# Eight weight loads per stage as whole half rows, a ring of four v rows with spare u buffers, a third weight half chunk kept, and diagonals and weights computed earlier

**Trace summary.** The page is one execution under the profiler, slowest core; times in us unless marked ns, Lnnn a source line. Parts: engine busy times, 40 slices in busy tenths (PEclk is TensorE's granted clock), DMA queues, the critical chain, the costliest instruction groups (busy, mean ns, idle before and its releaser), DMA issues.

```text
span 3117.5 us, 32793 instructions
## 1 busy us (share of the span) xinstructions
PE 2839.3 (91%) x11360; PEld 1701.1 (55%) x11360; DVE 1906.9 (61%) x4102; ACT 860.9 (28%) x2130; POOL 1262.6 (41%) x1159
## 2 busy tenths in 40 slices
PE   8789888898888998968878998999999999999998
PEld 4334333343333443423323677998676775986675
DVE  4576756767557676656653335564675774763674
ACT  3232212222122221212211232222342442231342
POOL 1287766877857778676773002332000000000000
PEclk9999999999999899999999999999999999999999
DMA  6899999999999999999997537575553653444561
GB/s 215 309 370 405 405 405 406 402 403 405 399 403 398 399 406 393 401 392 408 409 409 261 172 122 165 143 174 153 177 202 108 230 203 104 150 143 174 169 203 68
DMA packets 434112, 878.01 MB, mean 282 GB/s; under 512 B 54347, under 2 KB 218987, under 8 KB 433820
## 3 DMA queue, kind: packets, MB, share of 16 engines
q0 software_dynamic: 150112, 547.27, 44.7%
q1 hardware_dynamic: 280752, 328.32, 32.2%
q10 hardware_dynamic: 3084, 0.31, 0.1%
HBM read 874.66 MB, written 1.16 MB: 281 GB/s over the span
## 4 chain that ended last, share of the span: by engine, by line
PE 56%; DMA 20%; POOL 12%; issue 5%; DVE 4%; ACT 3%; SPq 1%; POOLq 0%; DVEq 0%; ACTq 0%
DMA arena<-in_peer_v,arena 16%; PE pb L1417 13%; PE pb L1319 9%; PE pb L1780 6%; POOL arena L3991 6%; PE pb L1499 5%; POOL arena L3978 5%; PE pb L811 5%; PE pb L1653 5%; DMA arena<-in_peer_u,arena 4%; PE pb L1469 2%; PE pb L1650 2%; PE pb L720 2%; ACT arena L3656 2%; PE pb L1333 1%
## 5 line engine op out<-in xcount | busy, mean ns | idle before, releaser
L1319 PE MATMUL pb<-arena,hT 128*128 128x512 f32 x2016 | 969.6, 614 | 201.9 <-DMA arena<-in_peer_v,arena 176.5
L1319 PEld LDWEIGHTS pb<-arena,hT 128*128 128x128 f32 x2016 | 365.4, 193 | 732.8 <-issue 650.0
L2497 DVE CUSTOM_DVE_ANT_0 arena<-arena,xn 128x1024 f32<-128x1024 f32 x410 | 507.7, 1240 | 343.3 <-DMA arena<-in_peer_u,arena 342.3
L3991 POOL DMA_INDIRECT arena<-in_peer_v,arena x512 | 564.5, 1103 | 229.2 <-issue 117.0
L3978 POOL DMA_INDIRECT arena<-in_peer_u,arena x512 | 544.6, 1064 | 196.9 <-issue 145.5
L3901 POOL TENSOR_TENSOR st<-st,mhalf 128x1 f32<-128x1 f32 (+1 forms) x46 | 33.5, 728 | 1204.2 <-DVE st L1990 897.3
L811 PE MATMUL pb<-arena,hT 128*128 128x512 f32 x752 | 344.2, 600 | 7.7 <-ACT arena L3291 2.8
L1417 PE MATMUL pb<-arena 128*128 128x256 f32 x1280 | 285.3, 380 | 4.5 <-ACT arena L3622 3.3
L1417 PEld LDWEIGHTS pb<-arena 128*128 128x128 f32 x1280 | 242.7, 190 | 42.2 <-issue 9.2
L811 PEld LDWEIGHTS pb<-arena,hT 128*128 128x128 f32 x752 | 140.5, 191 | 175.9 <-issue 163.2
L1417 PE MATMUL pb<-arena,hT 128*128 128x256 f32 x960 | 221.2, 381 | 2.1 <-ACT hT L3217 2.1
(11 more groups left out here) (420 smaller groups left out, 3601.0 us busy)
## 6 DMA issues: line engine op xcount, KB each, us to landing
arena<-in_w_in SPq DMA_DIRECT2D x48, 1024.0 KB, 11.9
arena<-in_ffn_w_gate SPq DMA_DIRECT2D x44, 1024.0 KB, 5.5
arena<-in_ffn_w_up SPq DMA_DIRECT2D x44, 1024.0 KB, 8.1
arena<-in_ffn_w_down SPq DMA_DIRECT2D x44, 1024.0 KB, 10.1
arena<-in_attn_w_in SPq DMA_DIRECT2D x72, 512.0 KB, 7.0
arena<-in_ret_w_in SPq DMA_DIRECT2D x16, 2048.0 KB, 8.1
arena<-in_peer_w_q SPq DMA_DIRECT2D x28, 1024.0 KB, 11.7
arena<-in_w_out SPq DMA_DIRECT2D x16, 1024.0 KB, 11.7
```

The lines of the kernel that those rows point to most:

```text
L1319: ins = nc.tensor.matmul(pb[:, 2 * t + half, :], diag[:, n % DIAGS, :], vrow[:, n % RING_V, half * CH:(half + 1) * CH], start=n % PICKS == ...
L2497: V.tensor_tensor_reduce(out=row, in0=row, in1=xn[:, n // PICKS % NT, :] if n < first else pflat[:, 0:D], scale=1.0, scalar=0.0, op0=ALU.m ...
L3991: G.indirect_dma_start(out=vrow[:, n % RING_V, :], out_offset=None, in_=table_v, in_offset=bass.IndirectOffsetOnAxis(ap=eid[:, u % 4, k:k ...
```

**Starting point.**

| what | before |
|---|---|
| median of 3 runs | 3126.06 us (3119.24 to 3126.21) |
| the profiled execution: time, span | 3119.3 us, 3117.5 us |
| TensorE, VectorE, ScalarE, GpSimd busy | 91%, 61%, 28%, 41% of the span |
| bytes moved | 878.01 MB, of which gathers (q0) 547.27 MB |
| DMA rate, 500 to 1500 us | 401 GB/s mean, busy share 1.02 to 1.04 |
| the last `v` row of the first block has landed | at about 1683 us |

**Reference program.**

```python
def peer(xn, w_q, keys1, keys2, u, v):
    q = (xt @ w_q).reshape(T, PEER_HEADS, 2, PEER_HALF)
    ...                     # product-key top 16 of 16384 experts: experts, gates
    def block(args):        # blocks of 128 tokens
        xb, eb, gb = args
        ub = jnp.take(u, eb, axis=0)                  # (128 tokens, 128 picks, 1024)
        hb = jax.nn.gelu(jnp.einsum('tkd,td->tk', ub, xb), approximate=False)
        vb = jnp.take(v, eb, axis=0)
        return jnp.einsum('tk,tkd->td', gb * hb, vb)

for i in range(DEPTH):      # DEPTH = 2; the first block
    proj = rmsnorm(x, norm_mix[i]) @ w_in[i]          # 1024 x 3088
    ...                                               # attention, convolution, gated linear attention
    x = x + mixed @ w_out[i]                          # 1024 x 1024
    x = x + peer(rmsnorm(x, norm_ffn[i]), peer_w_q[i], ...)   # w_q: 1024 x 2048
```

**Modification.**

- The `v` ring has four buffers in place of six; the two that are freed hold a third kept half chunk, (`q`, 2, 1), which a layer's second tile then no longer loads.
- `v` rows 500 to 505 (six of the last sixteen) are gathered into the six `u` buffers once the last `u` rows in them have been used.
- In stages 1 to 3 the first two chunks of the projection and the output matrix are loaded as pieces of 256 inputs by 1024 outputs (4 KB a row) in place of 512 by 512 (2 KB a row); TensorE uses such a piece for two PSUM banks in turn.
- The slots of the pieces around these move by a few picks.
- VectorE makes a head's weights before the first dot of the next head (it was after the second), and the reciprocal of the softmax sum after the fifteenth dot of the head itself.
- `LAG_V` goes from 18 to 19, `LAG_DIAG` from 19 to 16, `LAG_SUM` from 21 to 19.

```diff
@@ -48,7 +48,7 @@
 NKEY = 128
 TOPK = 16
 RING = 6
-RING_V = 6
+RING_V = 4
 EARLY = 4
 DIAGS = 8
 
...
@@ -168,7 +168,7 @@
 BANKED = 26
 PICKS = PH * TOPK
 SHARED = STAGES * PICKS - TOPK
-LAG_V, LAG_DIAG, LAG_SUM = 18, 19, 21
+LAG_V, LAG_DIAG, LAG_SUM = 19, 16, 19
 
 
 EVEN = (2, 3, 4, 5, 6, 7, 8, 9)
...
@@ -187,28 +187,45 @@
     i, h = divmod(u - 1, PH)
     return ROUTE_STEPS[(0, 1, 1, 2)[i]][h]
...
+def in_u_row(n):
+
+    return SHARED + RING_V <= n < SHARED + RING_V + RING
+
+
+def u_turn(n):
+
+    return STAGES * PICKS + n - SHARED - RING_V
+
+
+def v_turn(n):
+
+    return n if n < SHARED + RING_V else n - RING
+
+
 HALF = KD // 2 * CH
 NHALF = 3
 IN_ORDER = (4, 0, 1, 5, 2, 3)
-KEPT = (("q", 3, 1), ("q", 3, 0),)
+KEPT = (("q", 3, 1), ("q", 3, 0), ("q", 2, 1))
...
+        def v_place(n):
+
+            return urow[:, u_turn(n) % RING, :] if in_u_row(n) else vrow[:, v_turn(n) % RING_V, :]
+
         kept_place = [arena[:, NHALF * HALF:2 * SLOT]]
         score = part(PH, 2, NKEY)
         rs2 = part(2, NKEY)
@@ -357,6 +379,7 @@
         bT = part(2, P)
         zc = part(2, P + 2)
         stt = part(NCH, SEQ)
+        kept_place.append(part(HALF))
         kept_place.append(part(HALF))
         sgr = part(GH, GDV)
         zg, lg, cb, eb, qb, kd = (part(P) for _ in range(6))
...
@@ -815,6 +838,22 @@
                     if between is not None:
                         between(k)
                 held[0] = after
+                return ins
+
+            def wide_piece(outs, piece, first, last):
+
+                n = halves.n
+                halves.add(1)
+                s = n % NHALF
+                pe.wait_ge(h_ready[s], 16 * (n // NHALF + 1))
+                wk = wh[:, s, :].rearrange("p (k c n) -> p k c n", k=2, c=2)
+                for k in range(2):
+                    for c in range(2):
+                        ins = nc.tensor.matmul(outs[c], h1[:, 2 * piece + k, :], wk[:, k, c, :],
+                                               start=first and k == 0, stop=last and k == 1)
+                        if k == 0 and c == 0:
+                            free_half(ins)
+                held[0] = h_free[s]
                 return ins
 
             def awake(n):
...
@@ -1170,14 +1209,16 @@
                 yield "trg"
                 pe.wait_ge(took[0], acted(i, "p4"))
                 transposes("gT", [proj[:, 1792 + b * P:1792 + (b + 1) * P] for b in range(2)])
-                yield from chunk(0, "p0")
-
-                def decayed_keys():
-                    yield "kdn"
-                    pe.wait_ge(dve_pe, from_dve.add(1))
-                    transposes("kdT", [kd[:]])
-
-                yield from chunk(1, "p1", decayed_keys)
+                pair = []
+                for n, name in enumerate(("p0a", "p0b", "p1a", "p1b")):
+                    yield name
+                    if n == 0:
+                        pair = [act_bank("p0"), act_bank("p1")]
+                    ins = wide_piece(pair, n, n == 0, n == 3)
+                ins.then_inc(filled[0], 2)
+                yield "kdn"
+                pe.wait_ge(dve_pe, from_dve.add(1))
+                transposes("kdT", [kd[:]])
                 yield "c0"
                 contractions(0)
 
...
@@ -1254,8 +1295,8 @@
                     if c == 0:
                         pe.wait_ge(dve_pe, from_dve.add(1))
                         pe.wait_ge(took[0], acted(i, "ogT"))
-                    outs.append(dve_bank())
-                    half_chunk(outs[c], 1, first=1)
+                        outs = [dve_bank(), dve_bank()]
+                    wide_piece(outs, 2 + c, c == 0, False)
                     yield f"{('av', 'pv')[c]}3"
                     (weighted, attended)[c](3)
                 yield "trO"
@@ -1265,7 +1306,8 @@
                     yield f"o{c}a"
                     if c == 0:
                         pe.wait_ge(took[0], acted(i, "oT"))
-                    half_chunk(outs[c], 0, first=1).then_inc(filled[1], 1)
+                    ins = wide_piece(outs, c, False, c == 1)
+                ins.then_inc(filled[1], 2)
 
                 yield "hT2"
                 tile_to_hT(t, ("xT0", "xT1"))
...
@@ -1314,10 +1356,13 @@
                 if n % PICKS == 0:
                     pe.wait_ge(maps_read, (i + 1) * QH)
                 pe.wait_ge(diag_ready, n + 1)
-                pe.wait_ge(v_ready[n % RING_V], 16 * (n // RING_V + 1))
+                if in_u_row(n):
+                    pe.wait_ge(u_ready[u_turn(n) % RING], 16 * (u_turn(n) // RING + 1))
+                else:
+                    pe.wait_ge(v_ready[v_turn(n) % RING_V], 16 * (v_turn(n) // RING_V + 1))
                 for half in range(1 if n >= SHARED else 2):
                     ins = nc.tensor.matmul(pb[:, 2 * t + half, :], diag[:, n % DIAGS, :],
-                                           vrow[:, n % RING_V, half * CH:(half + 1) * CH],
+                                           v_place(n)[:, half * CH:(half + 1) * CH],
                                            start=n % PICKS == 0, stop=(n + 1) % PICKS == 0 or half == 1 and n + 1 == SHARED)
                 ins.then_inc(v_used, 1)
 
...
@@ -2561,11 +2606,11 @@
                 heads = STAGES * PH
                 for n in range(STAGES * PICKS):
                     u, k = divmod(n, TOPK)
+                    if k == 0 and u:
+                        weight(u - 1)
                     dot(n)
-                    if k == 0 and u:
-                        share(u - 1)
-                    if k == 1 and u:
-                        weight(u - 1)
+                    if k == TOPK - 2:
+                        share(u)
                     if 1 < u + 1 < heads:
                         if k == 0:
                             chosen = route(u + 1)
@@ -2574,14 +2619,16 @@
                     mixers.upto(n)
                     if n == PICKS * (STAGES - 1) + DVE_AT["xupd"]:
                         added(STAGES - 2)
-                share(heads - 1)
                 weight(heads - 1)
                 dve.wait_ge(wgt_ready, heads)
                 for n in range(SHARED, STAGES * PICKS):
-                    dve.wait_ge(v_ready[n % RING_V], 16 * (n // RING_V + 1))
+                    if in_u_row(n):
+                        dve.wait_ge(u_ready[u_turn(n) % RING], 16 * (u_turn(n) // RING + 1))
+                    else:
+                        dve.wait_ge(v_ready[v_turn(n) % RING_V], 16 * (v_turn(n) // RING_V + 1))
                     if n > SHARED:
                         dve.wait_ge(v_added, n - SHARED)
-                    V.scalar_tensor_tensor(out=x[:, NT - 1, CH:D], in0=vrow[:, n % RING_V, CH:D],
+                    V.scalar_tensor_tensor(out=x[:, NT - 1, CH:D], in0=v_place(n)[:, CH:D],
                                            scalar=wgt[:, (heads - 1) % 4, n % TOPK:n % TOPK + 1], in1=x[:, NT - 1, CH:D],
                                            op0=ALU.mult, op1=ALU.add).then_inc(v_added, 1)
                 dve.wait_ge(v_added, TOPK)
...
@@ -3455,15 +3502,15 @@
                 exponentials_of_decays()
                 yield "trg"
                 taken(gT[:, :, :], blocks(2))
-                yield "p0b"
-                copied(0)
                 for c in range(2):
                     yield f"decay{c}"
                     decays(c)
+                yield "p0b"
+                copied(0)
+                yield "p1b"
+                copied(1)
                 yield "kdn"
                 taken(kdn[:], wide(P))
-                yield "p1b"
-                copied(1)
                 yield "trq"
                 queries_turned()
                 yield "p5b"
...
@@ -3984,14 +4031,21 @@
                 u, k = divmod(n, TOPK)
                 if n == 0:
                     pool.wait_ge(toep_stored, 16)
-                if n >= RING_V:
-                    pool.wait_ge(v_used, n - RING_V + 1)
-                if n - RING_V >= SHARED:
-                    pool.wait_ge(v_added, n - RING_V - SHARED + 1)
+                if in_u_row(n):
+                    pool.wait_ge(u_used, u_turn(n) - RING + 1)
+                    ready = u_ready[u_turn(n) % RING]
+                else:
+                    m = v_turn(n)
+                    before = m - RING_V + (RING if m >= SHARED + 2 * RING_V else 0)
+                    if before >= 0:
+                        pool.wait_ge(v_used, before + 1)
+                    if before >= SHARED:
+                        pool.wait_ge(v_added, before - SHARED + 1)
+                    ready = v_ready[m % RING_V]
                 G.indirect_dma_start(
-                    out=vrow[:, n % RING_V, :], out_offset=None, in_=table_v,
+                    out=v_place(n), out_offset=None, in_=table_v,
                     in_offset=bass.IndirectOffsetOnAxis(ap=eid[:, u % 4, k:k + 1], axis=0)
-                ).then_inc(v_ready[n % RING_V], 16)
+                ).then_inc(ready, 16)
 
             def first_block():
                 mixers = Strewn(stage, early, POOL_AT)
...
@@ -4085,6 +4139,14 @@
```

(17 more changed lines are left out.)

**Forecast.** The prediction took the first block to be bound by its 16 DMA engines. Its terms, 5.2 + 2 + 4.8 + 2 = 14 us, all on the path, gave 3112 us, range 3096 to 3130 us.

**Effect.** New time over old: 1.0332, so slower.

The changed kernel takes 3226.64 us (median of 6 runs, 3213.59 to 3232.87), the kernel before 3121.3 us (median of 6). The ratio is 1.0332, with a 95% interval of 1.032 to 1.0344: 3.3% slower, some 104 us. The profiled execution has a span of 3211.7 us against 3117.5 us. Nearly all of the 94 us between them lies in the first block: VectorE's last addition of that block (the sums of the last `v` rows to `x`) starts at 1777.48 us in place of 1684.19 us.

A forecast was written before the change was run, and what follows sets the result against it.

The forecast's parts named there:

- the first block is bound by its DMA: First block, 500 to 1500 us: 16 DMA engines set the pace at 401 GB/s; TensorE's and VectorE's own work hardly counts.
- The step that failed: First block, v ring: earlier diagonals and weights cut lag in a buffer from three picks to none, so four buffers suffice.
- The rival that was written down: First block: TensorE falls behind, GpSimd's 83.7 us of waits double, 30 us empties the queue: 3144 us; slower had chance 0.15.
- The gains: First block: fewer weight loads 5.2, wide rows 2, spare buffers 4.8 and fewer GpSimd waits 2, together 14 us.
- the 5.2 us: Weight loads: third kept half chunk loaded once per layer, two loads of 1024 KB vanish, 2.1 MB at 401 GB/s.
- The 2 us for wide rows: Weight loads: 24 pieces in rows of 4 KB move faster over 25.2 MB; at most 3.3 us, 2 taken.
- 4.8 us for the spare buffers: End of first block: ten buffers in place of six for the last v rows give back 4.8 us of the rate dip.
- The last term: First block: fewer waits of GpSimd on TensorE, 83.7 us before and mostly hidden behind queued transfers, gain 2 us.

**Why the prediction was wrong.**

The prediction was 3112 us, in a range of 3096 to 3130 us; the kernel takes 3226.64 us. That the first block is bound by its DMA, and that idle moments of the DMA are what counts, held: the loss of some 104 us is a fall from 402 to 376 GB/s between 200 and 1600 us. The rest did not.

**The main cause: the change keeps the gather queue from being filled, in two ways, each of which alone costs 2.0 to 2.4%.** With the `v` ring cut from six to four buffers in the kernel before (and the third half chunk kept, nothing else) it took 3195.9 us, 1.0244 times the kernel before, some 76 us more. With `v` rows gathered 21 picks behind their `u` rows in place of 18 in the kernel before (that one number) it took 3184.36 us, 1.0199 times, some 62 us more. Taken out of the change one at a time, each leaves the other: with the ring at six again the changed kernel is at 1.0206, with the old lags (and the weights made late again) at 1.0203. With both the ring of four and the new order of `v` rows and products taken out, and the early diagonals and weights, the wide pieces and the spare buffers left in, it took 3124.52 us, 1.0005 times. Together they cost 104 us and not 138 us, which fits that both stop the same thing, GpSimd's issue of gathers, and a moment lost to one cannot be lost again to the other.

**The step that failed** was the one sentence that earlier diagonals and weights leave a `v` row in its buffer for no pick of lag where it was three, so that four buffers have as much room as six had. It took the lags for time spent in a buffer. They are places in programs. TensorE often used a row the moment it came: from 200 to 1600 us before, it waited for a `v` row 168 times, with 462 rows gathered. What fills a buffer is mostly the transfer. Before, a `v` gather landed 11.2 us after issue in that stretch, its product took about 1.96 us and the issue 0.95 us, 14.1 us together; six buffers turn over once in 18.2 us (1400 us / 462 x 6), so by this estimate 4 us were left for TensorE's delays by other pieces. With four buffers at the old pace there would be 12.1 us in all, less than those 14.1 us. What gave way was the queue: landing fell to 7.9 us with the ring of four alone, and the pace from one row in 3.03 us to one in 3.21 us (436 rows). GpSimd stood still for TensorE for 193.1 us in place of 97.3 us, and as it issues both rows in one order, `u` gathers stood still behind.

**The second cause was not seen at all.** The lags also set how far TensorE's other pieces are ahead of VectorE. A piece in slot s of TensorE stands behind a row that is gathered after `u` row s - 3 before, and after `u` row s in the changed kernel. VectorE asks for the first score map (attention scores that TensorE makes) in slot 63 and TensorE makes it in slot 65: before, that waited for `u` row 62, which VectorE had already used; now for `u` row 65, which it had not. VectorE's waits for score maps rose from 18.9 to 73.1 us (12 waits), the first of them from 0.34 to 8.10 us. While VectorE stands, its dots stand too, the `u` buffers stay full, and GpSimd's wait for dots rose from 12.8 to 33.1 us (65.2 us with the one number changed and the ring at six). With the one number changed the waits for score maps came to 74.4 us. That the number costs 62 us is shown; that it does so by the score maps is read from the traces. They are the largest share and not the whole: VectorE's waits for TensorE and ScalarE at all its lines rose from 37.3 to 230.5 us, to 246.7 us with the one number changed, and are 42.2 us in the run that has the old order, since the lag moved every meeting of the engines. That the diagonals and weights come earlier had no part in the loss: they stayed in the run that is even with the kernel before, where ScalarE waited 181.5 us for TensorE before its diagonals (5.3 us before) at no cost.

**The rival that was written down** (TensorE falls behind between rows, four buffers stop GpSimd more often, 3144 us) named the first cause, with the right wait. With the ring of four alone this wait doubled, as the rival supposed. But the rival let 30 us pass to the time, and 76 us passed. The 97.3 us of this wait before stood beside a rate of 402 GB/s; that a longer queue hid them, and that the further 95.8 us were mostly not hidden because the ring that shrank was that queue, fits the landing times (11.2 and 7.9 us) but was not measured by itself.

**The gains**, forecast as 14 us together. The 2.1 MB of weights were saved, but the 5.2 us for them cannot be seen beside the loss, and no run kept the third half chunk with a ring of six. The 2 us for wide rows and 4.8 us for the spare buffers were both in the run with the ring of six and the old order, and it was even with the kernel before (0.9994 to 1.0015), so these two together with the early diagonals gave at most 2 us. Its rate was 402 GB/s, as before. The Trainium skill, in "Perfetto Trace Analysis", section DMA Optimizations, says that going from 2 KB to 4 or 8 KB per transfer can improve throughput a great deal; in this case no run shows it, as 24 pieces of 1024 KB in rows of 4 KB in place of 2 KB are some 25 of 563 MB, too few to move the rate. The spare buffers did not shorten the end against the kernel before: from the last dot to the closing addition it took 28.6 us before, 28.0 us with them and a ring of six, and 36.0 us in the changed kernel, where GpSimd waits at the ring of four before it comes to the rows that may use the spare buffers (seven waits of 0.8 to 2.2 us for TensorE from 1736 to 1751 us). With a ring of four and the old lags the end took 37.4 us without them and 33.0 us with them (one execution each): they may give back part of what the smaller ring costs there. The last term, 2 us for fewer waits of GpSimd on TensorE, was right in its sign and wrong in its worth: with the new lags and a ring of six this wait fell from 97.3 to 52.9 us, and the kernel was 2% slower, since GpSimd then waited for VectorE.

What stays open: whether slots moved to suit the new lags would win the 62 us back was not tried, no run moved the score maps alone, and the two causes cannot be given fixed shares of the 104 us, as they overlap.

**What to carry to other kernels.**

Size a gather ring by time and not by the lags in the program: pace times buffers must cover issue, landing under load, use and the longest delay of the consumer, and when the ring is also what keeps the DMA queue full, a buffer less is paid in rate. When two in-order engines meet in a table of slots, work out for each meeting the last transfer that stands before it on the other engine, for any new lag; a lag that is moved by three picks moves every meeting by three picks. A wait that costs nothing because a queue hides it is not a measure of what more of the same wait costs, least of all if the change also shortens the queue.

**What the runs showed of the hardware that was not expected.**

A large part of a gather's landing time is queue: the same 128 rows of 4 KB landed in a median of 11.2 us before and 7.4 us after from 200 to 1600 us, with 402 and 376 GB/s, and in 5.3 us at the end of the changed kernel's first block (1740 to 1760 us, 270 GB/s). The Trainium skill, in "DMA: Bandwidth & Descriptors", section Issuing engines are not separate DMA queues, says that transfers issued by different engines run on the same 16 DMA engines and interleave. The traces agree in part: with the changed kernel's ring and lags but without its wide pieces, so in the same pieces of 512 columns, the SyncE queue's loads of `w_in` land in 10.5 us in place of 12.1 us while fewer gathers are queued; but those of `w_q` take 12.0 us in place of 11.8 us, and with the ring of four alone `w_in` still takes 11.8 us. Also not expected was how little idling shows: a DMA with a busy share of 0.96 to 1.02 in place of 1.02 to 1.03 (stretches of 200 us from 200 to 1600 us) is already 26 GB/s short.
